# Differential attention: the order of scores, minima and exponentials of the two components

## The diff under test

The six products are taken component by component instead of chunk by chunk. The minima of a component are reduced as soon as its three chunks are evacuated, with a signal for each component. ScalarE takes the first component's exponential at the beginning of its step, or behind the first group of items when that begins with the sums of squares (`sk`, `sq`) or the values' transposes (`vt`); the second component's exponential stays where both were.

```diff
                 def scores2(t, k):
 
                     h, i = divmod(t, NB2)
-                    j, c = divmod(k, 2)
+                    c, j = divmod(k, 3)
...
+                def powers(t, c):
+
+                    nq = NK2[t % NB2][1]
+                    st = st2[0:nq, t % 2, :]
+                    act.wait_ge(g("m_ready"), (L * NS2 + t) * 2 + c + 1)
+                    return nc.scalar.activation(SP[0:nq, t % 2, c, :], SP[0:nq, t % 2, c, :], ACT.Exp, scale=-1.0, bias=st[:, 8 + c:9 + c], accum_out=st[:, 10 + c:11 + c])
+
...
+                    short = any(it[0] in ("sk", "sq", "vt") for it in first[0:1])
+                    if t < NS2 and not short:
+                        powers(t, 0)
                     for it in first:
                         take(*it)
+                    if t < NS2 and short:
+                        powers(t, 0)
...
                     if t < NS2:
-                        nq = NK2[i][1]
-                        st = st2[0:nq, t % 2, :]
-                        act.wait_ge(g("m_ready"), L * NS2 + t + 1)
-                        for c in range(2):
-                            last = nc.scalar.activation(SP[0:nq, t % 2, c, :], SP[0:nq, t % 2, c, :], ACT.Exp, scale=-1.0, bias=st[:, 8 + c:9 + c], accum_out=st[:, 10 + c:11 + c])
-                        last.then_inc(g("e_ready"), 1)
+                        powers(t, 1).then_inc(g("e_ready"), 1)
...
                 def evacuate(t, k):
 
                     nq = NK2[t % NB2][1]
-                    j, c = divmod(k, 2)
+                    c, j = divmod(k, 3)
...
+                def lowest(t, c):
+
+                    st = st2[0:NK2[t % NB2][1], t % 2, :]
+                    dve.wait_ge(g("s_free"), (L * NS2 + t) * 6 + 3 * c + 3 + 3)
+                    V.tensor_reduce(st[:, 8 + c:9 + c], st[:, 3 * c:3 * c + 3], AX_X, ALU.min).then_inc(g("m_ready"), 1)
...
                     if t < NS2:
                         for k in range(3):
                             evacuate(t, k)
+                        lowest(t, 0)
...
                     if t < NS2:
                         for k in range(3, 6):
                             evacuate(t, k)
-                        nq = NK2[i][1]
-                        st = st2[0:nq, t % 2, :]
-                        dve.wait_ge(g("s_free"), (L * NS2 + t) * 6 + 6 + 3)
-                        V.tensor_reduce(st[:, 8:10], st[:, 0:6].rearrange("p (c j) -> p c j", c=2), AX_X, ALU.min).then_inc(g("m_ready"), 1)
+                        lowest(t, 1)
```

## The computation

```python
def attend(qb):
    s = jnp.einsum('bqhcd,bkhcd->bhcqk', qb, k).astype(jnp.float32) * scale
    p = jax.nn.softmax(s, axis=-1)
    a = p[:, :, 0] - lam_f * p[:, :, 1]
    o = jnp.einsum('bhqk,bkhd->bqhd', a, vf)
    return o.astype(v.dtype)
```

## Where the time went without the edit

| | us |
|---|---|
| median of 3 runs (lowest, highest) | 3454.13 (3453.22, 3454.65) |
| the profiled execution's own time | 3455.86 |
| its span in the profile | 3454.0 |
| TensorE busy | 3310.3 (96%) |
| DVE busy | 2053.9 (59%) |
| ScalarE (ACT) busy | 1567.5 (45%) |
| GpSimd (POOL) busy | 1464.2 (42%) |
| share of PE in the chain that ended last | 78% |
| share of DVE, of ACT in it | 11%, 4% |

### Profiler output for the unedited kernel

How to read it: one execution, slowest core, us unless ns; L and a number is a source line. 1 busy time by engine, 2 the same in 40 slices (tenths; PEclk the granted TensorE clock), 3 DMA queues, 4 the chain that set the end, 5 groups by cost and what they waited for, 6 DMA issues and landing times.

```text
span 3454.0 us, 57807 instructions
## 1 busy us (share of the span) xinstructions
PE 3310.3 (96%) x18080; PEld 2721.5 (79%) x18080; DVE 2053.9 (59%) x5228; ACT 1567.5 (45%) x3221; POOL 1464.2 (42%) x1830
## 2 busy tenths in 40 slices
PE   7999999999999999999999999999998999999988
PEld 6888886665788888886665789987886799888867
DVE  5767775667256767775666354267665232667653
ACT  5555543444155455443434143245654222556543
POOL 6655654332624665654332621233335222333352
PEclk9999999999999999999999999999999999999999
DMA  5111112110321111112110322211112421111124
GB/s 155 38 33 36 37 31 68 38 47 22 107 96 46 38 38 31 37 31 68 40 44 25 104 96 73 68 42 41 33 54 78 155 76 63 47 35 46 42 84 150
DMA packets 217930, 206.31 MB, mean 60 GB/s; under 512 B 17948, under 2 KB 185260, under 8 KB 216668
## 3 DMA queue, kind: packets, MB, share of 16 engines
q1 hardware_dynamic: 197536, 137.80, 14.0%
q0 software_dynamic: 12208, 47.03, 3.9%
q10 hardware_dynamic: 7920, 18.19, 1.6%
HBM read 148.04 MB, written 37.01 MB: 54 GB/s over the span
## 4 chain that ended last, share of the span: by engine, by line
PE 78%; DVE 11%; ACT 4%; issue 4%; DMA 2%; POOL 0%; SPq 0%; DVEq 0%; ACTq 0%; POOLq 0%
PE banks L1035 28%; PE banks L1321 8%; PE banks L1255 5%; PE banks L1203 5%; PE banks L1227 4%; PE banks L1408 4%; PE banks L1343 3%; PE banks L1073 2%; PE banks L1149 2%; PE banks L1399 2%; PE banks L1159 2%; PE banks L1282 2%; PE banks L1171 2%; DVE SM L2280 1%; PE banks L1385 1%
## 5 line engine op out<-in xcount | busy, mean ns | idle before, releaser
L1035 PE MATMUL banks<-H,whi 128*128 128x512 f32 x3200 | 1037.0, 405 | 5.0 <-ACT VT L1545 3.8
L1035 PEld LDWEIGHTS banks<-H,whi 128*128 128x128 f32 x3200 | 573.0, 188 | 174.4 <-issue 65.6
L1035 PE MATMUL banks<-H,wlo 128*128 128x512 f32 x1600 | 627.8, 392 | 0.0
L688 POOL CAST whi<-raw 128x1024 fp32r<-128x1024 f32 x150 | 167.5, 1117 | 866.6 <-PE banks L1035 350.4
L691 POOL TENSOR_TENSOR wlo<-raw,whi 128x256 fp32r<-128x256 f32 (+1 forms) x246 | 397.1, 1631 | 12.1
L1321 PE MATMUL banks<-H,whi 128*128 128x346 f32 (+1 forms) x1536 | 377.6, 329 | 2.6 <-ACT VK L1762 1.7
L1035 PEld LDWEIGHTS banks<-H,wlo 128*128 128x128 f32 x1600 | 301.0, 188 | 66.2
L2441 DVE TENSOR_SCALAR_CACHE_REDUCE SP<-banks 128x346 f32<-128x346 f32 (+3 forms) x432 | 201.4, 513 | 226.7 <-PE banks L1386 225.6
L1321 PEld LDWEIGHTS banks<-H,whi 128*128 128x128 f32 x1536 | 269.3, 191 | 9.9 <-issue 6.7
L1689 ACT ACTIVATE SM<-SM,stt 128x256 f32<-128x256 f32 (+1 forms) x256 | 124.8, 488 | 319.3 <-DVE stt L2285 319.3
L2148 DVE TENSOR_TENSOR EX<-EX,QB 128x128 f32<-128x128 f32 (+1 forms) x448 | 252.6, 588 | 2.4 <-issue 0.5
(11 more groups left out here) (311 smaller groups left out, 7396.1 us busy)
## 6 DMA issues: line engine op xcount, KB each, us to landing
raw<-in_w_in SPq DMA_DIRECT2D x148, 512.0 KB, 3.7
raw<-in_w_out SPq DMA_DIRECT2D x64, 256.0 KB, 2.6
XT<-x_resident POOLq DMA_DIRECT2D x18, 512.0 KB, 4.0
x_resident<-XT POOLq DMA_DIRECT2D x18, 512.0 KB, 2.9
raw<-in_w_out SPq DMA_DIRECT2D x18, 512.0 KB, 4.9
RQ<-QR SPq DMA_DIRECT2D x112, 64.0 KB, 2.0
XB<-x_resident POOLq DMA_DIRECT2D x14, 512.0 KB, 4.7
SR<-cat_resident SPq DMA_DIRECT2D x16, 448.0 KB, 3.6
```

The costliest lines, as they stand in the source:

```text
L688: link(nc.gpsimd.tensor_copy(hi, src))
L1035: last = nc.tensor.matmul(bank(half if bk is None else bk), w[:, slot, k, :], H[:, part, a:a + 512], start=k == 0 and n == 0, stop=k == DT ...
```

## Forecast, written ahead of the run

The prediction took TensorE to bound the second block's differential attention. Gains of 3.5 and 1.5 us a layer less 2 to 2.5 us of cost gave net 5 us in two layers: 3454.1 - 5 = 3449 us, range 3441 to 3456.

## Measured

Change in run time: -0.38%.

The changed kernel took 3441.24 us (median of 7 runs, 3436.36 to 3445.34), the kernel before 3454.20 us in the same session (7 runs, 3453.22 to 3456.84). The ratio is 0.9962 with a 95% interval of 0.9952 to 0.9973: 0.38% faster, 13 us. The profiled execution of the changed kernel took 3439.46 us, its span is 3437.6 us, 16.4 us shorter than the span of before.

The account below looks back on a forecast made before the run.

Parts of the forecast that it names:

- within 0.2%: Whole kernel: time stays within 0.2% of the kernel before, chance 0.61; faster by more had 0.30, slower by more 0.09.
- Three places a layer: Second block's attention: exponentials hold back the evacuation the transposed values need; gain limited by TensorE's waits to about 3.5 us.
- The last head, where the combination follows the exponentials, about 1.5 us a layer: Last head of each layer: two or three more places where combine follows the exponentials, gaining about 1.5 us.
- The cost of the extra reduction, 2 to 2.5 us a layer: DVE's added reduction ahead of the combination lengthens about 10 transpose waits a layer by 0.2 to 0.25 us each.
- the way to a slower kernel: Early exponential waits for late DVE, delaying the projection's evacuation on ScalarE: 12 us less the gain, 3461 us; slower, chance 0.09.
- Net 5 us: Both attention layers: 5 us gain less 2 to 2.5 us cost a layer, net 2.5 us a layer, 5 in two.

## Afterwards

### Why the prediction was right in its direction and too small

The forecast was 3449 us, 5 us faster, in a range of 3441 to 3456, with "within 0.2%" as the likeliest outcome. The kernel came to 3441.24 us, 13 us faster (0.38%), which is past the 0.2%. That it lies inside the range, by 0.24 us, is luck: three of its seven runs were below 3441 us.

**The main cause.** In one step of each head TensorE had nothing left to do until ScalarE was through both exponentials and the small evacuations that stand behind them in its order. With one exponential taken while the second component's products still run, these waits shrink by 0.6 to 1.2 us each (1.58 to 0.43 us ahead of the values' transposes of head 1), and TensorE's granted clock, which was at half behind three of the four of them in heads 1 and 2 of both layers in the trace of before, stays at full behind all four. With the early exponential in only 4 of a layer's 36 steps, those that lead to such waits, the kernel took 3442.2 us; in the other 32, 3450.6 us; with the new order of products and minima but no early exponential, 3457.6 us; the kernel before took 3452.6 us beside them. So the order alone gains nothing and costs about 5 us by the medians. Against it the four steps bring 15 us and the other 32 bring 7 us, but most of the latter doesn't add to the gain of the four: all 36 have a ratio of 0.9962 to the kernel before, the four 0.9967.

**"Three places a layer", where the exponentials hold back the evacuation that the values' transposes need, "about 3.5 us": the mechanism right, the size near.** The steps of block 2 in heads 1 and 2 and block 1 in head 3 lost 1.2, 1.1 and 0.6 us of idle time, 2.9 us. A fourth place, the sums of squares in head 0, lost 1.1 us (a wait of 1.37 us became 0.24). The forecast had not counted it, though the view that it read its waits from has it, with 1.4 us.

**"The last head, where the combination follows the exponentials, about 1.5 us a layer": wrong.** Its longest wait, for the combination of block 4, went from 3.31 to 3.23 us. ScalarE's exponentials did stand in the chain there (1.35 us), but DVE had three evacuations of the next block to do meanwhile, so that it waited only 0.55 us for them. That was spent again on the added reduction (0.16 us), on a pause of 0.32 us ahead of the scaling, and on the scaling and subtraction, which took 3.05 us in place of 3.02. A piece of the chain is not what can be gained: the next input was 0.55 us behind. Before, then after:

```profile
2622.74 0.17 DVE L2449 RECIPROCAL st<-st 128x2 f32<-128x2 f32 x1 [0.55 <-ACT SP L1958]
...
2626.14 2.06 PE L1399 MATMUL banks<-cst,SP 128*16 128x128 f32 x9 [3.31 <-DVE SP L2451]
```

```profile
2612.68 0.16 DVE L2455 TENSOR_REDUCE st<-st 128x1 f32<-128x3 f32 x1
...
2613.28 1.10 DVE L2463 TENSOR_SCALAR SP<-SP,st,nlam 128x1040 f32<-128x1040 f32 x1 [0.32 <-DVE st L2462]
...
2616.52 2.10 PE L1399 MATMUL banks<-cst,SP 128*16 128x128 f32 x9 [3.23 <-DVE SP L2464]
```

**"The cost of the extra reduction, 2 to 2.5 us a layer": the size fits the medians, the kind only in part.** The new order and its second reduction without any early exponential made the kernel 5.0 us slower by the medians (3457.6 against 3452.6, a ratio of 1.000 to 1.002), but the trace of that run has only 1.3 us more idle time of TensorE in both layers together. Another cost is what the forecast named as the way to a slower kernel, at another place: in head 0 the early exponential came ahead of ScalarE's copies of the transposes, the banks came free later, and TensorE waited 2.09 us in place of 0.95 (the first row is of before, the second of after). The forecast had named 3.1 and 1.6 us as the largest waits for ScalarE; the same view has 2.2 us for these copies, which it left out.

```profile
2337.79 0.66 PE L1399 MATMUL banks<-cst,SP 128*128 128x128 f32 x4 [0.95 <-ACT A2T L1926]
```

```profile
2333.41 0.66 PE L1399 MATMUL banks<-cst,SP 128*128 128x128 f32 x4 [2.09 <-ACT A2T L1933]
```

**"Net 5 us" of waits in two layers: the number fits, in part by luck, and it is not the whole.** In the profiled pair TensorE's idle time in the two attentions fell by 4.9 us. But that is a sum in which the last head was counted too high and a fourth place not at all. The step that failed is the sum itself: it priced a wait at its own length and had no term for the granted clock. The same matmuls took 11.1 us less there. Of that, 4.5 us (3 x 1.5) lie in the steps just behind the shortened waits. With these waits kept, but filled with products of constants, all four such steps ran at full clock and took 14.3 to 14.4 us in place of 15.9, so the clock is a cost of its own there; the whole kernel took 3450.4 us against 3452.6, a small difference (a ratio of 0.9980 to 0.9999). Between the traces of the run with no early exponential and the one with four, the clock's share was 6.3 us of 14.1.

The granted clock of every run, and not only of the profiled ones, says the same. Its mean was 0.9862 in the kernel before (27 runs), 0.9859 with the new order alone, 0.9885 with the early exponential in four steps, 0.9869 with it in the other 32, and 0.9877 with the waits filled. The difference, times a span of 3440 us, is an estimate of what the clock gave: about 8 us of the 10 between the kernel before and the four steps, 9 of the 15 between the order alone and the four, and 5 with the waits filled, where the added products took a part of it back.

The page "TensorE: Matmul & The Clock Gate" of the Trainium skill, section "What's actually happening", says that a gate passes either half or all of the clock according to how busy the array has recently been. The traces agree: behind a wait of 1.6 us the clock was 0.50 from 2490.0 to 2493.0 us, and 0.89 over the whole step; it was 1.00 over the same step behind 0.4 us or with the wait filled.

**What stays open.** The profiled pair shows 16.4 us, the medians 13. In the first step of both attentions the changed kernel's trace has a clock of 1.00 where the one before has 0.77 and 0.80, worth 2.8 us (12.0 against 14.8). But the kernel with the early exponential in the other 32 steps has it in that first step too, and its trace shows 0.78 and 0.79 there; so this part isn't shown to come from the change, and it is part of the 11.1 us. Nor are 2.9 us that the trace of after is ahead when it reaches the attention, in code that the change doesn't touch. On the other side, the first layer's attention ends with a wait of 2.9 us for GpSimd's split of the output weights; in the run with four early exponentials that wait isn't there. The mean granted clock of the changed kernel's seven runs is 0.9879, against 0.9862 for the kernel before in the session of the experiments: an estimate of 6 of the 13 us, across two sessions. Which term makes up the difference between 5.0 us of cost by the medians and 1.3 us by the trace, with the new order alone, is open too.

### What to carry to other kernels

When two halves of a softmax are independent, take the first half's exponential while the second half's products run, and look first at the steps where the scalar engine is the last to finish: here 4 steps of 36 gave as much as all of them. A reordering that makes room for it can have a price of its own (here 5 us by the medians, anything from 0 to 7 us by the interval), so measure it by itself. A wait on a tensor engine that is otherwise busy can cost more than its length: here 7 of 12 waits of 1.6 us had a stretch at half clock behind them, worth about 1.5 us each. Where the granted clock of a stretch is below 1.00, look for the wait ahead of it and add what the matmuls would give back. Before counting a piece of the chain as a gain, look how far behind it the next input stands.

### What the runs showed of the hardware that was not expected

A wait of 1.6 us, with two of 0.3 and 0.2 us shortly behind it, was enough for the granted clock to fall to half (2.4 to 1.2 GHz) behind it, but not each time. One execution of each kernel was traced. In block 2 of heads 1 and 2 of both layers, with both exponentials late ahead of it, the step had a mean clock of 0.89 in 3 of 4 cases in the kernel before, in 2 of 4 with the order alone and in 2 of 4 with the early exponential in the other 32 steps; with the wait filled it had 1.00 in all 4, and in the two kernels with the early exponential ahead of these steps in all 8. The matmuls of the first 12 were the same each time, and a step with the fall took 1.3 to 1.6 us more.

The same page and section of the Trainium skill says that the monitor's window runs free and does not start anew with a kernel, and that the point at which the clock changes varies for that reason. The 7 falls in 12 equal waits are consistent with that; that this is why is not shown.

How often the clock falls can set the spread of a kernel's runs. With the waits filled, the ten runs spread over 12.7 us; the fastest (3443.20 us) had a mean granted clock of 0.990 and the slowest (3455.91 us) 0.986, and 0.004 of 3450 us is 14 us. In the changed kernel it is something else: its fastest run (3436.36 us) and its slowest (3445.34 us) both had 0.988.
